# Decay exponents of a chunked scan from 27 rows and a mask product, on eight cores

## The edit

The exponent between two tokens s and l of a chunk is now written as a difference of a value of l and a value of s, plus the logarithm of dt of s. The running sums of all chunks are made at the start by two products (pe_cums), ln dt is taken once, and each of the two values is split into three bf16 parts that add up to the f32 one. They are transposed, stored to a DRAM scratch, and read back by POOL's queue for each chunk as 27 rows: 24 rows (three parts for eight heads) against rows of ones and zeros that pick the head, and three rows against ones. One bf16 product over these 27 rows, with a second one that adds a mask of 0 or -1e30, fills pb[0] for one direction and four heads. There are four such products and four exponentials of 128x512 per chunk in place of two. Yf, Yb, cbm and xdt go away; the product of C and B is copied by ScalarE, and VectorE multiplies it into the exponentials in place. The fixed orders change too: ScalarE takes the exponentials first, the gates of two chunks are projected and put through Silu together in every second step, with three buffers, the transposes of the output stand between exponents' products, and VectorE does the rope products last in a step.

```diff
-    Yf = m.sb("Yf", [128, 8, 128], F32); Yb = m.sb("Yb", [128, 8, 128], F32)
-    Ebs = [m.sb(f"Eb{i}", [128, 8, 128], BF16) for i in range(2)]
-    cbm = m.sb("cbm", [128, 2, 2, 128], BF16)
-    Wms = [m.sb(f"Wm{i}", [128, 2, 8, 128], BF16) for i in range(2)]
-    xdts = [m.sb(f"xdt{i}", [128, 2, 512], BF16) for i in range(2)]
+    sc_end = m.lo + 25 * 1024
+    RT = [[m.sb(f"RT{d}{i}", [32, 8, 128], BF16) for i in range(2)] for d in range(2)]
+    LU = [[m.sb(f"LU{d}{i}", [32, 128], BF16) for i in range(2)] for d in range(2)]
+    Es = [m.sb(f"E{i}", [128, 2, 8, 128], BF16) for i in range(2)]
+    cbs = [m.sb(f"cb{i}", [128, 2, 128], BF16) for i in range(2)]
+    mk = m.sb("mk", [128, 2, 128], BF16)
+    segT = m.sb("segT", [128, 12, 128], BF16)
+    i8 = m.sb("i8", [32, 8], F32)
+    sz2 = nc.alloc_sbuf_tensor_at("sz2", [128, 512], F32, offset=m.lo)
+    VU = nc.alloc_sbuf_tensor_at("VU", [128, 2, 256], F32, offset=m.lo - 32 - 3072 - 512 - 1024 - 8192)
+    lnd = nc.alloc_sbuf_tensor_at("lnd", [128, 256], F32, offset=m.lo - 32 - 3072 - 512 - 1024 - 8192 + 2048)
+    VUp = nc.alloc_sbuf_tensor_at("VUp", [128, 3, 512], BF16, offset=m.lo - 32 - 3072 - 512 - 1024 - 4096)
...
-        order += fsteps[ci][:1] + [("z", ci + 1)] + fsteps[ci][1:]
+        order += fsteps[ci] + ([("z", ci + 1), ("z", ci + 2)] if ci % 2 == 0 else [])
...
-    def pe_seg(ci, hg):
-        k = 2 * ci + hg
-        if k > 0:
-            pe.wait_ge(eb_ok.s, eb_ok.at(k - 1))
-        pe.wait_ge(yf_ok.s, yf_ok.at(ci))
-        pe.wait_ge(yb_ok.s, yb_ok.at(ci))
-        pe.matmul(pb[0][:, :], lhsT=c.SL, rhs=Yf[:, hg * 4:(hg + 1) * 4, :], start=True, stop=False)
-        pe.matmul(pb[0][:, :], lhsT=c.SU, rhs=Yb[:, hg * 4:(hg + 1) * 4, :], start=False, stop=True).then_inc(seg_mm.s, 1)
+    def pe_cums():
+
+        for d, mat in enumerate((c.TU, c.TL)):
+            ins = pe.matmul(pb[0][:, d * 128:(d + 1) * 128], lhsT=mat, rhs=aaw[:, d, :, :].rearrange("p t h -> p (t h)"), start=True, stop=True)
+        ins.then_inc(cum_mm.s, 1)
+
+    def pe_rows(r):
+
+        pe.wait_ge(parts.s, parts.at(2))
+        if r == 1:
+            pe.wait_ge(row_ok.s, row_ok.at(0))
+        for q in range(8 * r, min(8 * r + 8, 12)):
+            ins = pe.transpose(out=pbf(0)[:, (q - 8 * r) * 128:(q - 8 * r + 1) * 128], in_=VUp[:, q % 3, q // 3 * 128:(q // 3 + 1) * 128], identity=c.identb)
+        ins.then_inc(row_mm.s, 1)
+
+    def pe_seg(ci, k):
+
+        d, hg = k % 2, k // 2
+        n = 4 * ci + k
+        if n > 0:
+            pe.wait_ge(eb_ok.s, eb_ok.at(n - 1))
+        else:
+            pe.wait_ge(row_ok.s, row_ok.at(1))
+            pe.wait_ge(mk_ok.s, mk_ok.at(1))
+        if k == 0:
+            pe.wait_ge(rt_in[ci % 2].s, rt_in[ci % 2].at(4 * (ci // 2) + 3))
+        pe.matmul(pb[0][:, :], lhsT=LU[d][ci % 2][0:27, :], rhs=RT[d][ci % 2][0:27, hg * 4:(hg + 1) * 4, :], start=True, stop=False)
+        pe.matmul(pb[0][:, :], lhsT=c.identb, rhs=mk[:, d, :].unsqueeze(1).to_broadcast([128, 4, 128]), start=False, stop=True).then_inc(seg_mm.s, 1)
...
-            pe.wait_ge(ysum.s, ysum.at(ci - 1))
+            pe.wait_ge(yd_rd.s, yd_rd.at(ci - 1))
         for h in range(8):
+            xs = x_tok[:, ci, h * 64:(h + 1) * 64]
             for d in range(2):
-                pe.matmul(pb[3][:, h * 64:(h + 1) * 64], lhsT=Wm[:, d, h, :], rhs=xdt[:, d, h * 64:(h + 1) * 64], start=d == 0, stop=False)
-            ins = pe.matmul(pb[3][:, h * 64:(h + 1) * 64], lhsT=Dm[:, h, :], rhs=x_tok[:, ci, h * 64:(h + 1) * 64], start=False, stop=True)
+                pe.matmul(pb[3][:, h * 64:(h + 1) * 64], lhsT=Wm[:, d, h, :], rhs=xs, start=d == 0, stop=False)
+            ins = pe.matmul(pb[3][:, h * 64:(h + 1) * 64], lhsT=Dm[:, h, :], rhs=xs, start=False, stop=True)
...
+        pe_cums()
         for k, ci in enumerate(range(15, 0, -1)):
             for e in bsteps[k]:
                 pe_ent(e)
             pe_state(k, ci)
-            if k == 10:
-                pe_seg(0, 0); pe_cb(0); pe_seg(0, 1)
-            if k == 13:
-                pe_seg(1, 0)
-                pe_cb(1)
-                pe_seg(1, 1)
+            if k in (1, 2):
+                pe_rows(k - 1)
+            if k in (9, 12):
+                pe_seg(k // 12, 0)
+                pe_cb(k // 12)
+                pe_seg(k // 12, 1)
+            if k in (10, 13):
+                pe_seg(k // 13, 2)
+                pe_seg(k // 13, 3)
...
-            pe_z(ci + 1)
             if ci + 2 < 16:
                 pe_seg(ci + 2, 1)
             if ci > 0:
                 pe_tr(ci - 1)
+            if ci + 2 < 16:
+                pe_seg(ci + 2, 2)
             if ci + 1 < 16:
                 pe_state(16 + ci, ci + 1)
+            if ci + 2 < 16:
+                pe_seg(ci + 2, 3)
             for e in fsteps[ci][1:]:
                 pe_ent(e)
+            if ci % 2 == 0:
+                pe_z(ci + 1)
+                pe_z(ci + 2)
...
+    def act_rows(r):
+        w = 1024 - 512 * r
+        act.activation(out=segT[:, 8 * r:8 * r + w // 128, :].rearrange("p q l -> p (q l)"), in_=pbf(0)[:, 0:w], func=AF.Copy)._wait_ge(row_mm.s, row_mm.at(r)).then_inc(row_ok.s, 1)
+
+    def act_exp(ci, k):
+        d, hg = k % 2, k // 2
+        if k == 0 and ci > 1:
+            act.wait_ge(yd_mm.s, yd_mm.at(ci - 2))
+        act.activation(out=Es[ci % 2][:, d, hg * 4:(hg + 1) * 4, :], in_=pb[0][:, :].rearrange("p (h l) -> p h l", l=128), func=AF.Exp)._wait_ge(
+            seg_mm.s, seg_mm.at(4 * ci + k)).then_inc(eb_ok.s, 1)
+
+    def act_cb(ci):
+        if ci > 1:
             act.wait_ge(wm.s, wm.at(2 * ci - 3))
-        act.activation(out=Ebs[ci % 2][:, hg * 4:(hg + 1) * 4, :], in_=pb[0][:, :].rearrange("p (h l) -> p h l", l=128), func=AF.Exp)._wait_ge(
-            seg_mm.s, seg_mm.at(2 * ci + hg)).then_inc(eb_ok.s, 1)
+        act.activation(out=cbs[ci % 2][:], in_=pb[2][:, 0:256].rearrange("p (g l) -> p g l", l=128), func=AF.Copy)._wait_ge(cb_mm.s, cb_mm.at(ci)).then_inc(cb_ok.s, 1)
...
                 act_hfb(0)
-            if k == 13:
-                act_exp(1, 0); act_exp(1, 1)
         act_z(0)
         for ci in range(16):
+            if ci + 2 < 16:
+                act_exp(ci + 2, 0)
+                act_cb(ci + 2)
+            act_hfb(ci + 1)
             for e in fsteps[ci][:1]:
                 act_ent(e)
-            if ci + 2 < 16:
-                act_exp(ci + 2, 0)
-            act_z(ci + 1)
-            act_hfb(ci + 1)
             if ci + 2 < 16:
                 act_exp(ci + 2, 1)
             if ci > 0:
                 act_ssm(ci - 1)
+            if ci + 2 < 16:
+                act_exp(ci + 2, 2)
+                act_exp(ci + 2, 3)
+            for e in fsteps[ci][1:]:
+                act_ent(e)
             if ci < 15:
                 act_finish(ci)
-            for e in fsteps[ci][1:]:
-                act_ent(e)
+            if ci % 2 == 0:
+                act_z(ci + 1)
+                act_z(ci + 2)
...
-    def dve_yf(ci):
-        if ci > 0:
-            dve.wait_ge(seg_mm.s, seg_mm.at(2 * ci - 1))
-        dve.tensor_tensor(out=Yf[:], in0=c.TU.unsqueeze(1).to_broadcast([128, 8, 128]), in1=bc3(aaw[:, 0, ci, :], 8, 128), op=ALU.mult).then_inc(yf_ok.s, 1)
+    def dve_rows():
+
+        dve.tensor_scalar(out=lnd[:], in0=dtw[:].rearrange("p d t h -> p (d t h)"), scalar1=1e-37, scalar2=None, op0=ALU.max).then_inc(lnd_in.s, 1)
+        for d, mat in enumerate((c.TU, c.TL)):
+            dve.tensor_scalar(out=mk[:, d, :], in0=mat, scalar1=1.0, scalar2=1e30, op0=ALU.subtract, op1=ALU.mult).then_inc(mk_ok.s, 1)
+        step(dve.tensor_copy(out=VU[:, 0, :], in_=pb[0][:, 0:256])._wait_ge(cum_mm.s, cum_mm.at(0)))
+        dve.wait_ge(st.s, c.nd)
+        step(dve.tensor_tensor(out=VU[:, 1, :], in0=lnd[:], in1=VU[:, 0, :], op=ALU.subtract)._wait_ge(lnd_ok.s, lnd_ok.at(0)))
+        vu = VU[:].rearrange("p k x -> p (k x)")
+        for i in range(3):
+            dve.tensor_copy(out=VUp[:, i, :], in_=vu)._wait_ge(st.s, c.nd).then_inc(parts.s, 1)
+            if i < 2:
+                step(dve.tensor_tensor(out=vu, in0=vu, in1=VUp[:, i, :], op=ALU.subtract)._wait_ge(parts.s, parts.at(i)))
+        dve.wait_ge(i8_ok.s, i8_ok.at(1))
+        for d in range(2):
+            for i in range(2):
+                dve.tensor_copy(out=RT[d][i][:], in_=i8[:].unsqueeze(2).to_broadcast([32, 8, 128])).then_inc(ind_ok.s, 1)
 
     def dve_w(ci):
-        Wm = Wms[ci % 2]; xdt = xdts[ci % 2]
-        if ci > 0:
-            dve.wait_ge(wm.s, wm.at(2 * ci - 1))
-        dve.wait_ge(cb_mm.s, cb_mm.at(ci))
-        for d, mask in enumerate((c.TU, c.TL)):
-            dve.tensor_tensor(out=cbm[:, :, d, :], in0=pb[2][:, 0:256].rearrange("p (g l) -> p g l", l=128), in1=mask.unsqueeze(1).to_broadcast([128, 2, 128]),
-                              op=ALU.mult).then_inc(cbm_ok.s, 1)
-        if ci >= 2:
-            dve.wait_ge(yd_mm.s, yd_mm.at(ci - 2))
```

(121 more changed lines are left out.)

15 lines of the change are left out of this document (5 added, 10 removed).

## What the kernel has to compute

```
def segsum(a):
    cs = cumsum(a, axis=-1)
    seg = cs[..., :, None] - cs[..., None, :]
    return where(tril(ones), seg, -inf)

def ssd_chunked(xdt, adt, bm, cm):          # once forward, once on the flipped sequence
    a_cs = cumsum(a)                         # a = dt * A, per chunk of 128
    decay_in = exp(segsum(a))
    cb = einsum('bclgn,bcsgn->bgcls', cq, bq)
    y_diag = einsum('bgcls,bgrcls,bcsgrp->bclgrp', cb, decay_in, x * dt)
    states = einsum('bcsgn,bgrcs,bcsgrp->bcgrpn', bq, exp(a_cs[-1] - a_cs), x * dt)
    h = exp(a_cs[-1]) * h + states           # from chunk to chunk
    y_off = einsum('bclgn,bcgrpn,bgrcl->bclgrp', cq, h, exp(a_cs))
    return y_diag + y_off

y = y_forward + y_backward + skip
out = rmsnorm(y * silu(z))                   # in two groups of 256
```

## Where the time went without the edit

| what | value |
|---|---|
| time, three runs | 1685.65, 1685.7, 1711.02 us |
| the profiled execution | 1686.06 us, span of its slowest core 1685.0 us (others from 1670.5) |
| busy over the span | PE 1523.2 us (90%), ACT 1035.2 (61%), DVE 950.7 (56%), POOL 207.6 (12%) |
| mean granted TensorE clock, core by core | 0.961 to 0.968 of full speed |
| one exponential of the scan, 128x512 | 595 ns |
| one Silu of a gate, 128x512 | 597 ns |
| one DMA issue of POOL later in the kernel (L2395) | 881 ns |

### Its profile

One profiled execution on the slowest core, in us unless ns is written; L12 is line 12 of the kernel. 1 busy time (PEld: TensorE's weight loads), 2 busy tenths in 40 slices (PEclk: granted clock), 3 DMA queues, 4 the chain that ended last, 5 costly groups with the idle time before them and its releaser, 6 DMA issues.

```text
span 1685.0 us, 27931 instructions; the slowest of 8 cores (1670.5 to 1685.0 us)
## 1 busy us (share of the span) xinstructions
PE 1523.2 (90%) x10083; PEld 676.4 (40%) x10083; DVE 950.7 (56%) x1460; ACT 1035.2 (61%) x1429; POOL 207.6 (12%) x260
## 2 busy tenths in 40 slices
PE   4699799798777779999999999997999999999998
PEld 1455455443333332333333333344444444444443
DVE  0355568757897854665663343367555554555544
ACT  0356677544555489999999899944544431344421
POOL 0100010011111115000011000000122310122200
PEclk9699899999999889999999999998999999999999
DMA  9867155033021056243334210148569972578622
GB/s 253 169 188 251 16 66 64 26 101 66 11 66 38 22 145 171 78 130 88 98 95 101 59 31 22 40 101 251 101 76 134 111 100 106 107 78 78 64 80 96
DMA packets 195208, 163.30 MB, mean 97 GB/s; under 512 B 122450, under 2 KB 168658, under 8 KB 195075
## 3 DMA queue, kind: packets, MB, share of 16 engines
q0 software_dynamic: 120848, 47.74, 24.1%
q1 hardware_dynamic: 70068, 109.59, 20.6%
q10 hardware_dynamic: 4160, 4.19, 0.9%
HBM read 174.15 MB, written 28.25 MB: 120 GB/s over the span
## 4 chain that ended last, share of the span: by engine, by line
PE 73%; DVE 10%; issue 6%; ACT 5%; DMA 4%; SPq 1%; DVEq 0%; POOL 0%; ACTq 0%; POOLq 0%
PE ps L1799 12%; PE ps L2472 9%; PE ps L2451 9%; PE ps L2459 9%; PE ps L1767 7%; PE ps L455 5%; PE ps L1831 4%; PE ps L1042 3%; PE ps L160 2%; PE ps L2132 2%; DMA wabh<-w_ada 2%; PE ps L433 2%; PE ps L417 1%; PE ps L1035 1%; DVE o L1936 1%
## 5 line engine op out<-in xcount | busy, mean ns | idle before, releaser
L1882 ACT ACTIVATE PT<-ps 128x1024 bf16<-128x1024 f32 x512 | 476.9, 1046 | 13.5 <-PE ps L1767 11.9
L1799 PE MATMUL ps<-PT,vA 64*128 64x512 bf16 x2048 | 306.1, 379 | 7.2 <-DVE o L1936 4.0
L1767 PE MATMUL ps<-qT,kT 64*128 64x512 bf16 x1024 | 202.0, 387 | 5.6 <-ACT PT L1882 2.7
L2451 PE MATMUL ps<-h2T,wgb 128*128 128x512 bf16 (+1 forms) x880 | 163.7, 336 | 5.2 <-ACT fraw L2493 4.1
L2459 PE MATMUL ps<-h2T,wub 128*128 128x512 bf16 x704 | 160.5, 381 | 0.0
L2472 PE MATMUL ps<-wfob,actT 128*128 128x512 bf16 x704 | 152.3, 379 | 0.0
L1799 PEld LDWEIGHTS ps<-PT,vA 64*128 64x128 bf16 x2048 | 104.6, 95 | 76.4 <-issue 18.7
L2500 ACT ACTIVATE facc<-facc 128x1024 f32<-128x1024 f32 x44 | 46.5, 1057 | 116.0 <-DVE facc L2530 116.0
L1767 PEld LDWEIGHTS ps<-qT,kT 64*128 64x128 bf16 x1024 | 56.2, 93 | 151.0 <-issue 146.5
L2451 PEld LDWEIGHTS ps<-h2T,wgb 128*128 128x128 bf16 x880 | 76.2, 98 | 93.9 <-issue 6.8
L1831 PE MATMUL ps<-PT,ones_b 128*32 128x512 bf16 x1024 | 102.7, 391 | 0.0
(11 more groups left out here) (346 smaller groups left out, 2352.3 us busy)
## 6 DMA issues: line engine op xcount, KB each, us to landing
wab<-w_ada SPq DMA_DIRECT2D x18, 1024.0 KB, 8.7
xt<-x SPq DMA_DIRECT2D x32, 512.0 KB, 9.4
wgb<-w_ffn_in POOLq DMA_DIRECT2D x44, 256.0 KB, 4.5
wub<-w_ffn_in POOLq DMA_DIRECT2D x44, 256.0 KB, 5.5
r<-erec SPq DMA_DIRECT2D x16, 512.0 KB, 4.3
opx<-x SPq DMA_DIRECT2D x16, 512.0 KB, 6.9
x1s<-x1t SPq DMA_DIRECT2D x16, 512.0 KB, 8.5
xr<-x1s SPq DMA_DIRECT2D x16, 512.0 KB, 3.3
```

What stands on the lines that cost most here:

```text
L1767: ins = pe.matmul(pb[2 * (n % 2) + w][:, :], lhsT=kT[rows, c.kph(2 * h + mp), j * 128:(j + 1) * 128], rhs=qT[rows, qg % 2, 2 * h + mp, :], ...
L1799: return pe.matmul(bank(0 if rows is lo else 1, u)[:, :], lhsT=vA[rows, c.vph(kt), h * 128:(h + 1) * 128], rhs=PT[n % NPT][rows, w * 512:( ...
L1882: act.activation(out=PT[n % NPT][:], in_=ps[:, b:b + 1024], func=AF.Exp, scale=0.125)._wait_ge(sc_ok.s, sc_ok.at(n)).then_inc(pt_ok.s, 1)
L2451: ins = pe.matmul(pb[k % 2][:, 0:r1 - r0], lhsT=wgb[wj][:, kc, :], rhs=h2T[:, kc, t0 - 1 + r0:t0 - 1 + r1], start=kc == 0, stop=kc == 7)
```

## Measured

The edit saved 1.2% of the run time.

The kernel with the change takes 1664.9 to 1666.3 us, against 1685.7 us; the ratio is 0.9879, with a 95% interval from 0.9857 to 0.9902: 1.2% faster. Executions in which four of the cores ran at a lower granted clock and took over 1% longer are left out of every ratio here, for all kernels: with the change, two of five, at 1704.7 and 1723.2 us.

What follows compares the result with a forecast made beforehand. The prediction took VectorE as the forward scan's limit and, with no engine then forcing more than 9 us per chunk, chose a 10.5 us period: 1685.7 - 43 + 6 for late row loads is 1649 us, range 1630 to 1672.

Steps and rivals of the forecast that it cites:

- late row loads: Forward scan: POOL issues four row loads per chunk behind the rope sums; three or four times late, 6 us in all.
- the dropped products: Forward scan, VectorE: Yf (16.1 us), cbm (10.5) and xdt (18.0) go, 44.6 us over 15 chunks, 3.0 us each.
- The period of 10.5 us: Forward scan: Hf update recurs every 10.5 us instead of 13.4, as coupled engines need over 9; saves about 43 us.
- The preparation costs 4 us, given back by cheaper exponents: Stage start: VectorE gets some 9 us of preparation, 4 us charged, given back by cheaper exponents of the first two chunks.
- ScalarE's table loads: Per chunk ScalarE loses half of two 1.28 us loads, gains about 1.5 us of other work; stays near 8 us.
- The other side: Forward scan: row loads late for every chunk, period stays 13.4 us, 5 us of preparation stay; 1690 us.

## Afterwards

### Why the forecast of a faster kernel held, and why it was 16 us too low

The forecast was 1649 us, and 1630 to 1672; the time was 1665. The gain is 1.2%, inside the band within 2% that was given 0.41, while over 2% was given 0.55. The forecast put the gain into the forward scan, 13.4 us per chunk down to 10.5, took 6 us of it back for late row loads, and called the rest even.

**Main cause: VectorE's load set the time of the forward part, and it lost 57 us of busy time.** It was busy 171.2 of 201.5 us there and is busy 114.5 of 172.6, or 7.6 us per chunk where the forecast had 7.7. (The forecast counted the dropped products a little low: their rows held 13 or 14 of them, so their means add up to 3.4 us a chunk and not 3.0.) With its dropped products put back, and nothing else undone, the mean forward part went from 166.4 to 183.8 us and the kernel to 1681.6 us; with POOL's product put back too, to 202.9 us, the value before the change, and to 1699.4 us. So both halves count: VectorE's own products, and the time it was held while POOL did its product of the same kind. That the last value is that of before is in part chance, since VectorE was then busy 184.5 us where it had been 171.2, and the changed kernel has row waits that the old one had not. No run put the f32 products of the exponents back: TensorE spent 63.0 us on these products before and 47.7 after, and what that was worth isn't shown.

The hold by POOL is seen in the Hf decay, in the mean 1362 ns before (684 in the median, 2381 at the longest) and 685 after, and in the exponentials' product, 685 ns with VectorE's products put back and 1064 with POOL's too. The Trainium skill (SBUF — State Buffer, section "SBUF: two separate sides") says that VectorE and GpSimd share one pair of ports under an exclusive lock, and that whoever comes second is blocked for the whole instruction; of VectorE's instructions it names those in a two-port mode, and those with two inputs in SBUF against a POOL instruction that reads SBUF. The trace agrees as far as it goes: an Hf decay, both inputs in SBUF, that began 0.07 us after a POOL product of 1.90 us took 2.38 us, 1.7 more than the median, while a sum with one input in PSUM that ran beside another POOL product of 1.90 us took 0.67.

**The period was near for the best cores and missed for the slowest.** The period of 10.5 us was a choice between the 9 us that the busiest engine needed and the old 13.4, not worked out. 10.5 us times 15 is 157.5 us, and 163.5 with the 6 us for late rows; the eight cores took 158.6 to 177.7 us, mean 166.4, and the one that set the time 172.7, which is 11.5 us per chunk. Before the change they lay within 201.5 and 208.4. On the slowest core TensorE was busy 9.2 us per chunk, where the forecast had 8 to 9. The step that failed is taking one period for all cores. The core with 158.6 us had TensorE busy for 131.6 us at a granted clock of 0.90, and idle for 27.0, of which 6.4 for rows; the one with 172.7 us had it busy for 137.8 us at 0.87, and idle for 34.9, of which 12.5 for rows. So of the 14 us between them 6 are busy time of TensorE, with the same products at a lower clock, and 8 are time in which it stood. The two levels of the clock are half and full speed, and on the slowest core it fell right after the 4.1 us in which TensorE stood for the first row load: a product of 0.37 us then took 0.60. The row loads don't make the spread: asked for one step earlier, with at most 1.7 us of row waits on any core, the cores still took 147.4 to 168.5 us. Most of it lies in the first four of the fifteen periods (43.2 us on the 158.6 us core, 53.0 on the 172.7 us one), and its cause stays open.

**Late row loads: the mechanism was right, the size wrong.** The forecast had three or four of them late behind a rope sum, for 6 us. Three were, for 1.4, 3.1 and 3.9 us on the slowest core, and a fourth, the first, waited 4.1 us behind the q weights on the same queue, which the forecast left out: 12.5 us in all, and 6 to 13 on the eight cores. With every row load asked for one step earlier, ahead of the q weights and of the rope sums, they cost TensorE nothing on the slowest core and the kernel took 1657.4 us, 7.8 less; part came back as a wait of 2 to 8 us for the q weights.

**"The preparation costs 4 us, given back by cheaper exponents" failed.** The first half was right: the first Hb update of the backward part comes 11.2 us after the stage's start where it came after 7.6. The second was wrong: the backward part, forecast as even, grew from 81.0 to 89.7 us. TensorE was busy 78.6 us in it where it was 74.0, at a granted clock of 0.88 and no longer 0.95, and idle 4.1 us longer. The exponents are one part of it: each chunk now has four pairs of products that go through one bank, two and two in a backward step for the first two chunks, and TensorE waited 5.9 us for exponentials in the middle of steps. But it had waited 4.3 us for them before the change as well. With one pair per step these waits were 0.5 us, the backward part had a mean of 78.1 us in place of 89.0, below the 80.5 of the kernel before, and the kernel took 1659.8 us. So the order of the exponents is worth more than the whole loss, but how much of the loss it caused, beside the preparation, isn't separated. Spread exponents and earlier row loads together gave 1653.3 us, 4 us from the forecast.

**Missing from the sum: a wait of 5.9 us at the start of attention,** on all eight cores. POOL writes a constant of attention behind its last rope sum, and VectorE now does the rope products last in a step, so the constant comes 8.1 us after the last Hf update on the slowest core where it came 2.9 us after it; before, no core waited for it. What it cost was not tested by a run: everything behind the last Hf update is 2.5 us longer on the slowest core and 3.7 in the mean.

**ScalarE's table loads were counted as load, and they act as a wait.** The forecast set two exponentials and a copy against one saved load per chunk, and saw an engine with slack. It has slack (110 of 172.6 us busy), but TensorE waits for its exponentials, 20.3 us on the slowest core, and a load stands in front of some of them. With one gate per step, and so twelve more loads of 1.28 us, TensorE waited 33.5 us for exponentials and the forward part had a mean of 180.1 us in place of 166.4; the loads' own share in that isn't separated from that of the gates' new place. The Trainium skill (ScalarE: Activation LUTs, section "What ACT_TABLE_LOAD costs") gives about 1283 ns for a load, and adds a drain of about 1380 ns. This trace has 1283 for the load and no such drain, and the measurement decides: the load at 406.94 us starts 0.01 us after the end of the instruction ahead of it, and the Silu 0.02 us after the end of the load. The effects overlap (17.4 us for VectorE's products, 19.1 for POOL's, 13.7 for the gates, out of 36.5 us of mean gain), so they are not shares of one sum.

**The other side.** That the row loads would be late for every chunk and hold the period at 13.4 us didn't happen: POOL runs up to two steps ahead while no rope sum stands in its way, and on the slowest core four of the fourteen chunks' loads were waited for.

### What to carry to other kernels

When the busiest engine of a loop is relieved, read next which waits were hidden in its shadow: loads that are asked for behind another engine's wait, function table loads between a producer and its bank, a constant written last. Products that go one after another through one bank are better kept apart in the program order, also in the part before the loop: here that alone took the backward part from 89.0 to 78.1 us. On several cores, forecast the slowest one, not the typical one: with VectorE as the limit the cores of this loop lay within 7 us, without it within 19.

### What the runs showed of the hardware

- A two-input VectorE product of bf16 from SBUF (the exponentials with cb, 128x1024) took 685 ns in the mean without POOL's product and 1064 ns where POOL did a 1.95 us product in each step. A VectorE sum with one input in PSUM took 0.67 us with a POOL product of 1.90 us beside it.
- A POOL issue of a small row load took 507 and 523 ns in the mean (L1599, L1600), where an issue of POOL for 256 KB took 881. The forecast had charged nearly 0.9 us for each row load. Whether the size or the shape of the transfer makes the difference wasn't tested.
- Open: on some cores the third or fourth period of the Hf update takes 16 to 18 us where others take 8 to 11, with ScalarE held 3 to 8 us before a copy of a q product on some of them by something that the profile does not name ("remote"). It stood in the changed kernel and in the one whose row loads are asked for one step earlier alike. No run was made on it, so the spread between cores is only partly explained.
